# Attention in plain fp32 on half arrays in place of three split products

**Profiler page.** How to read it: one execution, slowest core, us unless ns; L and a number is a source line. 1 busy time by engine, 2 the same in 40 slices (tenths; PEclk the granted TensorE clock), 3 DMA queues, 4 the chain that set the end, 5 groups by cost and what they waited for, 6 DMA issues and landing times.

```text
span 526.9 us, 8483 instructions; the slowest of 8 cores (524.3 to 526.9 us)
## 1 busy us (share of the span) xinstructions
PE 509.2 (97%) x3400; PEld 473.1 (90%) x3400; DVE 396.3 (75%) x542; ACT 358.1 (68%) x610; POOL 22.7 (4%) x33
## 2 busy tenths in 40 slices
PE   4999999999999999999999999999999999999994
PEld 4998888899889998899999999999999878888883
DVE  2976578873388725889688899995887868898873
ACT  5956886643775436856657979894465669898851
POOL 1000001000000000000000130001000000000000
PEclk9989999999999999999999999999999989999998
DMA  8821412110312011131099998878888399999941
GB/s 196 297 78 56 160 40 81 41 40 3 120 40 81 1 71 50 41 121 41 1 282 338 333 336 308 250 267 277 285 261 260 87 314 297 342 346 318 336 156 40
DMA packets 27430, 92.11 MB, mean 175 GB/s; under 512 B 3584, under 2 KB 5120, under 8 KB 27392
## 3 DMA queue, kind: packets, MB, share of 16 engines
q1 hardware_dynamic: 27104, 91.42, 53.2%
q10 hardware_dynamic: 288, 0.16, 0.1%
HBM read 91.04 MB, written 0.52 MB: 174 GB/s over the span
## 4 chain that ended last, share of the span: by engine, by line
PE 78%; DVE 15%; issue 2%; DMA 2%; ACT 2%; SPq 0%; DVEq 0%; ACTq 0%
PE acc L1355 10%; DVE w_lob L833 8%; PE acc L1274 6%; PE acc L1273 6%; PE acc L1275 6%; PE acc L1255 4%; PE acc L1254 4%; PE acc L1253 4%; PE acc L1358 4%; PE acc L1557 3%; PE acc L1558 3%; PE acc L1559 3%; PE acc L1592 3%; PE acc L1590 3%; PE acc L1591 3%; PE acc L1292 2%
## 5 line engine op out<-in xcount | busy, mean ns | idle before, releaser
L833 DVE TENSOR_TENSOR w_lob<-w_rawb,w_hib 128x1024 fp32r<-128x1024 f32 x138 | 163.9, 1231 | 10.7 <-ACT w_hib L516 10.3
L516 ACT ACTIVATE w_hib<-w_rawb 128x1024 fp32r<-128x1024 f32 x138 | 137.6, 1047 | 3.0 <-DMA w_rawb<-in_weights 3.0
L1355 PE MATMUL acc<-h_parts,w_hib 128*128 128x288 f32 x256 | 62.9, 336 | 0.9 <-DVE act_sb L1100 0.9
L1355 PE MATMUL acc<-hidden_parts,w_hib 128*128 128x288 f32 x256 | 63.0, 340 | 0.0
L1358 PE MATMUL acc<-hidden_parts,w_lob 128*128 128x144 f32 x256 | 58.0, 232 | 0.0
L1358 PE MATMUL acc<-h_parts,w_lob 128*128 128x144 f32 x256 | 55.3, 236 | 0.6 <-DVE h_parts L1086 0.6
L1253 PE MATMUL acc<-w_hia,x_gain_parts 128*128 128x256 f32 x192 | 54.5, 284 | 0.0
L1255 PE MATMUL acc<-w_loa,x_gain_parts 128*128 128x256 f32 x192 | 54.3, 283 | 0.0
L1254 PE MATMUL acc<-w_hia,x_gain_parts 128*128 128x256 f32 x192 | 54.3, 283 | 0.0
L605 ACT ACTIVATE logit<-acc,neg_decay_cols,key_scale 128x144 f32<-128x144 f32 x128 | 49.9, 490 | 5.5 <-PE acc L1327 3.4
L1274 PE MATMUL acc<-x_gain_parts,w_hia 128*128 128x512 f32 x128 | 50.1, 391 | 0.0
(11 more groups left out here) (212 smaller groups left out, 1188.2 us busy)
## 6 DMA issues: line engine op xcount, KB each, us to landing
w_rawb<-in_weights SPq DMA_DIRECT2D x138, 512.0 KB, 7.7
w_rawa<-in_weights SPq DMA_DIRECT2D x21, 512.0 KB, 3.3
x_stage<-in_x_t SPq DMA_DIRECT2D x7, 512.0 KB, 10.9
w_vg_raw<-in_w_vg SPq DMA_DIRECT2D x7, 136.0 KB, 11.5
residual<-in_x_own SPq DMA_DIRECT2D x1, 576.0 KB, 6.5
w_rawq<-in_weights SPq DMA_DIRECT2D x1, 512.0 KB, 4.2
gain_row<-in_gain_out SPq DMA_DIRECT2D x1, 512.0 KB, 9.0
out<-y_nat SPq DMA_DIRECT2D x2, 256.0 KB, 2.3
```

What stands on the lines that cost most here:

```text
L516: act.activation(hi[:, :], raw[:, :], ACT.Copy).then_inc(w_hi, 1)
L833: dve.tensor_tensor(lo[:, :], raw[:, :], hi[:, :].bitcast(F32), ALU.subtract).then_inc(w_lo, 1)
L1355: wide = lambda: pe.matmul(dst[:, 0:Q2], hi[:, w], src[:, k * Q2:(k + 1) * Q2], start=first, stop=last)
```

**Starting point.**

| What | Value |
|---|---|
| Time, median of 3 | 530.55 us (529.57 to 555.59) |
| Profiled execution, its own time | 528.67 us |
| Profiled execution, span of the slowest core | 526.9 us |
| TensorE matmuls, busy | 509.2 us (97%) |
| TensorE weight loads, busy | 473.1 us (90%) |
| VectorE, busy | 396.3 us (75%) |
| ScalarE, busy | 358.1 us (68%) |
| Chain that ended last | PE 78%, DVE 15% |

**Computes.**

```python
def fox_attention(h, w_qkv, w_f, b_f, w_o):
    """logit[t,s] = q_t.k_s/sqrt(d) + sum_{s<j<=t} log f_j."""
    q, k, v = jnp.split(h @ w_qkv, 3, axis=-1)          # 16 heads of 64
    log_f = jax.nn.log_sigmoid(h @ w_f + b_f)
    cum = jnp.cumsum(log_f, axis=1)
    logits = jnp.einsum('bqhd,bkhd->bhqk', q_i, k) * scale
    logits = logits + (c_i.transpose(0, 2, 1)[..., :, None] - cum_t[..., None, :])
    p = jax.nn.softmax(jnp.where(mask, logits, NEG_INF), axis=-1)
    o = jnp.einsum('bhqk,bkhd->bqhd', p, v)
    return o @ w_o
# around it: h = h + mixer(rmsnorm(h)); h = h + relu(rmsnorm(h) @ w1)**2 @ w2;
# then a pooling mixer, a second MLP and a last rmsnorm
```

**Patch.** Queries, keys, values and probabilities are kept whole in fp32, and their splits on ScalarE and VectorE go. The scores of each head are one fp32 product with that head's 64 partitions as contraction (a row half of the array); the weighted values and the sums of probabilities are fp32 products with 64 output partitions (a column half). The two heads of a pair stand one after the other in the program. ScalarE no longer packs the sums of the two heads, as they land on their own partitions. VectorE adds the mask to the logits of the last two key tiles. Scores of two key tiles share two PSUM banks, one bank a head. The bank of the second key projection and that of the gate's columns change places.

```diff
 def sums(p):
     pe.wait_ge(sum_step, 3 * p + 3)
-    if p:
-        pe.wait_ge(sum_packed, 2 * p)
-    pe.matmul(bank(7, Q2), ones[:, :], sum_tmp[:, 0:Q2], start=True, stop=True).then_inc(sum_full, 1)
+    if SUM_BANKS[p] in PV_BANKS[:p]:
+        pe.wait_ge(o_done, p)
...
+    for half in range(2):
+        mm = pe.matmul(sum_psum(p)[half * HD:(half + 1) * HD, :], ones[:, 0:HD], sum_tmp[:, half * QN:(half + 1) * QN],
+                       start=True, stop=True)
+    mm.then_inc(sum_full, 1)

 def scores(p):
...
-        pe.matmul(dst, k_hi[:, kt], q_hi[p % 2][:, :], start=True, stop=False)
-        pe.matmul(dst, k_hi[:, kt], q_lo[p % 2][:, :], start=False, stop=False)
-        mm = pe.matmul(dst, k_lo[:, kt], q_hi[p % 2][:, :], start=False, stop=not masked)
-        if masked:
-            m = t - (NT - 2)
-            mm = pe.matmul(dst, ident_r[:, :], mask_r[:, m * Q2:(m + 1) * Q2], start=False, stop=True)
+    for b in range(NT // 2):
+        done = NT // 2 * p + b
+        if b % 2 == 0:
+            pe.wait_ge(k_done, 2 * p + b // 2 + 1)
+        if done >= 2:
+            pe.wait_ge(s_used, 4 * (done - 1))
...
+        for t in (2 * b, 2 * b + 1):
+            for half in range(2):
+                r = slice(half * HD, (half + 1) * HD)
+                mm = pe.matmul(score_psum(t, half), k_sb[r, t * P:(t + 1) * P], q_sb[p % 2][r, :], start=True, stop=True)
         mm.then_inc(s_full, 1)
         if p < PAIRS - 1:
-            key_step(p + 1, 0, t)
+            for k in (2 * b, 2 * b + 1):
+                key_step(p + 1, 0, k)

 def weighted_values(p):
...
-        pe.matmul(out_v, v_hi[:, v], p_hi[p % 2][:, q], start=(t == 0), stop=False)
-        pe.matmul(out_v, v_lo[:, v], p_hi[p % 2][:, q], start=False, stop=False)
-        mm = pe.matmul(out_v, v_hi[:, v], p_lo[p % 2][:, q], start=False, stop=(t == NT - 1))
+        for half in range(2):
+            c, q = t * VQ + p % 2 * P + half * HD, t * Q2 + half * QN
+            mm = pe.matmul(out_v[half * HD:(half + 1) * HD, :], v_sb[:, c:c + HD], logit[p % 2][:, q:q + QN],
+                           start=(t == 0), stop=(t == NT - 1))

 # VectorE, at the head of maximum(p)
+    for t, cols in ((NT - 2, HALO), (NT - 1, QN)):
+        v, m = (a[:, c * Q2:(c + 1) * Q2].rearrange("p (h n) -> p h n", h=2)[:, :, 0:cols] for a, c in (
+            (logit[p % 2], t), (mask_sb, t - NT + 2)))
+        dve.tensor_tensor(v, v, m, ALU.add).then_inc(masked, 1)
...
 # VectorE: v_part, k_part, q_low, prob_part (the low parts) go; ScalarE: q_high, prob_part, pack_sums go
-    dve.tensor_tensor(p_lo[p % 2][:, c], logit[p % 2][:, c], p_hi[p % 2][:, c].bitcast(F32), ALU.subtract).then_inc(p_lo_done, 1)
-    act.activation(p_hi[p % 2][:, c], logit[p % 2][:, c], ACT.Copy).then_inc(p_hi_done, 1)
-    act.activation(sum_own[r, :], bank(7)[r, half * QN:(half + 1) * QN], ACT.Copy).then_inc(sum_packed, 1)
```

More of the change, by code:

```diff
@@ L137, in build @@
         ident = at("ident", [P, P], F32, 0)
-        ident_r = at("ident_r", [P, P], F32R, 512)
         ones = at("ones", [P, P], F32, 1024)
-        mask_r = at("mask_r", [P, 2 * Q2], F32R, 1536)
+        mask_sb = at("mask", [P, 2 * Q2], F32, 1536)
         gain_sb = at("gains", [P, 4 * KD], F32, 3840)
@@ L164, in build @@
         VK = 80 * KB
[L165 to L168, removed]
+        v_sb = at("values", [P, NT * VQ], F32, VK)
+        k_sb = at("keys", [P, T], F32, VK + 16 * KB)
         sq_x = [at(f"x_squares{i}", [P, T], F32, VK + 16 * KB + 4 * KB * i) for i in range(SQ_BUFS)]
@@ L176, in build @@
         vg_hi = at("w_vg_hi", [P, KD * VG], F32R, RA + 4 * KD * VG)
-        mask_f32 = at("mask_f32", [P, 2 * Q2], F32, LP + 33 * KB)
         logit = [at(f"logit{i}", [P, NT * Q2], F32, LP + 9216 * i) for i in range(2)]
-        p_lo = [at(f"p_lo{i}", [P, NT * Q2], F32R, LP + 9216 * i) for i in range(2)]
-        p_hi = [at(f"p_hi{i}", [P, NT * Q2], F32R, LP + 18432 + 9216 * i) for i in range(2)]
         max_tmp = [at(f"max_tmp{i}", [P, NT * Q2 // 2], F32, LP + 18432 + 9216 * i) for i in range(2)]
@@ L184, in build @@
         HT = 189 * KB
-        q_hi = [at(f"q_hi{i}", [P, Q2], F32R, HT + 1152 * i) for i in range(2)]
-        q_lo = [at(f"q_lo{i}", [P, Q2], F32R, HT + 2304 + 1152 * i) for i in range(2)]
+        q_sb = [at(f"queries{i}", [P, QN], F32, HT + 576 * i) for i in range(2)]
         SC = HT + 4608
@@ L190, in build @@
         rstd_row = at("rstd_row", [P, QN], F32, SC + 5760)
-        sum_own = at("sum_own", [P, QN], F32, SC + 6912)
         row_inv = at("row_inv", [P, QN], F32, SC + 7488)
@@ L194, in build @@
         q_half = at("q_half", [P, QN], F32, SC + 8640)
-        q_f32 = at("q_f32", [P, QN], F32, SC + 9216)
         diag = at("rstd_diagonals", [P, 2 * P], F32, SC)
@@ L256, in build @@
         w_hi, w_lo, dn0_used, up1_used, dn1_used = (sem(n) for n in ("w_hi", "w_lo", "dn0_used", "up1_used", "dn1_used"))
-        consts_ready, q_zeroed, e_zeroed = sem("consts_ready"), sem("q_zeroed"), sem("e_zeroed")
+        consts_ready, e_zeroed, masked = sem("consts_ready"), sem("e_zeroed"), sem("masked")
         xg_hi, xg_lo, sq_done, sq_added = sem("xg_hi"), sem("xg_lo"), sem("sq_done"), sem("sq_added")
@@ L264, in build @@
         proj_full = sem("proj_full")
-        v_hi_done, v_lo_done = sem("v_hi_done"), sem("v_lo_done")
-        scale_done, k_hi_done, k_lo_done = sem("scale_done"), sem("k_hi_done"), sem("k_lo_done")
-        q_half_done, q_step, q_hi_done, q_lo_done = (sem(n) for n in ("q_half_done", "q_step", "q_hi_done", "q_lo_done"))
+        v_done = sem("v_done")
+        scale_done, k_done = sem("scale_done"), sem("k_done")
+        q_half_done, q_step = sem("q_half_done"), sem("q_step")
         s_full, s_used = sem("s_full"), sem("s_used")
         max_step, max_done, sub_done, exp_done = sem("max_step"), sem("max_done"), sem("sub_done"), sem("exp_done")
-        p_hi_done, p_lo_done = sem("p_hi_done"), sem("p_lo_done")
-        sum_step, sum_full, sum_packed, inv_done = sem("sum_step"), sem("sum_full"), sem("sum_packed"), sem("inv_done")
+        sum_step, sum_full, inv_done = sem("sum_step"), sem("sum_full"), sem("inv_done")
         pv_full, o_done, o_hi_done, o_lo_done = sem("pv_full"), sem("o_done"), sem("o_hi_done"), sem("o_lo_done")
@@ L299, in build @@
         PROJ = {name: n for n, name in enumerate(proj)}
-        K1_BANK, COL_BANK = 3, 7
+        K1_BANK, COL_BANK = 7, 3
         LATER_V_BANKS = (4, 5, 0, 1, 2, 3, 4, 5)
@@ L316, in proj_bank, with score_psum, sum_psum @@
             return proj_banks[n]
-        PV_BANKS = [6] * (PAIRS - 1) + [4]
+        PV_BANKS, SUM_BANKS = [6] * (PAIRS - 1) + [4], [6] * (PAIRS - 1) + [5]
+        def score_psum(t, half):
+            return bank(t // 2 % 2 * 2 + half)[:, t % 2 * QN:(t % 2 + 1) * QN]
+        def sum_psum(p):
+            return bank(SUM_BANKS[p])[:, QN:Q2]
         O_BANKS, DN0_BANKS = tuple(range(KD)), (6, 7)
@@ L416, in load_unit @@
                     elif b == 3:
-                        sp.wait_ge(s_full, NT * PAIRS)
+                        sp.wait_ge(s_full, NT // 2 * PAIRS)
                     elif b < RING_B - 2:
@@ L436, in _ @@
             sp.dma_start(ident[:, :], ident_in).then_inc(ident_s, 16)
-            sp.dma_start(mask_f32[:, :], mask).then_inc(mask_s, 16)
+            sp.dma_start(mask_sb[:, :], mask).then_inc(mask_s, 16)
             sp.dma_start(bf_sb[:, :], b_f.to_broadcast([P, HEADS])).then_inc(bf_s, 16)
@@ L464, in _ @@
             gp.memset(ones[:, :], 1.0).then_inc(consts_ready, 1)
-            for i in range(2):
-                gp.memset(q_hi[i][:, :].bitcast(F32), 0.0).then_inc(q_zeroed, 1)
-                gp.memset(q_lo[i][:, :].bitcast(F32), 0.0).then_inc(q_zeroed, 1)
             gp.memset(gate_e[:, 0:HEADS], 0.0).then_inc(e_zeroed, 1)
@@ L530, in v_part @@
                     act.wait_ge(pv_full, 2 * q)
-                act.activation(v_hi[:, t * VQ:(t + 1) * VQ], bank(proj_bank(n), VQ), ACT.Copy,
-                               scale=rstd_col[:, t:t + 1]).then_inc(v_hi_done, 1)
+                act.activation(v_sb[:, t * VQ:(t + 1) * VQ], bank(proj_bank(n), VQ), ACT.Copy,
+                               scale=rstd_col[:, t:t + 1]).then_inc(v_done, 1)
             def k_part(p, c):
@@ L536, in k_part @@
                 act.wait_ge(proj_full, n + 1)
-                act.activation(k_hi[:, c * HALF:(c + 1) * HALF], bank(proj_bank(n)), ACT.Copy).then_inc(k_hi_done, 1)
+                act.activation(k_sb[:, c * HALF:(c + 1) * HALF], bank(proj_bank(n)), ACT.Copy).then_inc(k_done, 1)
             def q_halves(p):
@@ L544, in q_halves @@
                 act.activation(q_half[:, :], ps[:, proj_bank(n) * HALF + QN:proj_bank(n) * HALF + Q2], ACT.Copy).then_inc(q_half_done, 1)
[L546 to L552, removed]
             act.dma_start(gain_sb[:, :], gains).then_inc(gains_s, 16)
@@ L574, in _ @@
             split_until(1)
[L575 to L578, removed]
             split_until(2)
@@ L596, in _ @@
```

(167 more changed lines are left out.)

**Effect.** New time over old: 1.0224, so slower.

The changed kernel took 541.46 us (median of 4, 541.16 to 542.39) against 530.10 us for the kernel before (median of 4: the three executions of the table above and one more). Some executions fall into a slower state whatever the kernel, as the one of 555.59 us did, and the ratio leaves them out: 1.0224, 95% interval 1.0206 to 1.0242. The changed kernel is slower by about 12 us.

A forecast was written before the change was run, and what follows sets the result against it. TensorE was taken to bound the attention. Cheaper scores, weighted values and sums save 19 us over 8 pairs, layout changes cost 8 us, net 11 us less: 520 us, with a range of 506 to 546.

The forecast's parts named there:

- The step that failed: In the attention, TensorE is busy without a gap in both stretches, so only its own time per pair of heads counts.
- the likeliest case: For the whole kernel, 520 us, net 11 us less; faster by over 2% was given 0.48.
- The sum for the products: On TensorE, scores, weighted values and sums save 19 us over 8 pairs, layout changes cost 8 us; net 11 us less.
- Weighted values: TensorE's products of the weighted values: 17 x 0.12 = 2.04 us a pair instead of 3.20, 1.16 less.
- Halves that work at once: In the half-array products, one head's second instruction runs beside the other's first: n tiles take 2n + 1 slots of 0.12 us.
- Changes of layout: Between whole and half array, each may empty the pipeline, up to 0.16 us; half taken for 96 changes, 8 us.
- Scores: TensorE's score products, four groups of two tiles a pair: 4 x 0.60 instead of 8 x 0.40 + 2 x 0.13, 1.07 us less.
- The strongest way to the other side: On TensorE, halves don't overlap: scores cost 3.7 us more, weighted values 5.8 more, changes 8 more; 548 us.
- VectorE's mask: In the attention, the mask that VectorE takes on pays nothing directly, as VectorE works half the time.

**Why the prediction was wrong.**

**The main cause of the slowdown was a wait that the change adds, not its arithmetic.** Weighted values and sums of a pair of heads came to share a PSUM bank, so TensorE had to wait, ahead of the weighted values of six pairs, until VectorE had taken the reciprocal of the sums, which stood late in VectorE's order. The trace of the changed kernel shows 13.2 us of idle time there, each gap ending about 0.1 us after the reciprocal. With the reciprocal moved forward in VectorE's order and nothing else changed, the kernel took 522.56 us, on a chip where the kernel before took 528.66 and the changed kernel, which didn't run there, would stand at 1.0224 x 528.66 = 540.5 us. With the wait alone put into the kernel before, that kernel took 578.87 us. A bank of their own for the sums, which would do away with the wait itself, wasn't tried.

**The step that failed** was the first one: that TensorE is busy without a gap, so that only its own time per pair of heads counts and the work of VectorE and ScalarE pays nothing either way. TensorE without a gap described the kernel before. VectorE busy half the time was true of one of the two stretches read for it (20.05 of 40 us), not of the other (23.85 of 30 us). The change makes TensorE wait for VectorE: its weighted values begin with `pe.wait_ge(inv_done, p + 1)`, a line that the excerpt of the diff above doesn't show. That wait was left out of the sum. It could have been bounded blind: the reciprocal ended at 110.67 us in the trace before, and the weighted values of that pair started at 104.25, so 6.4 us a pair. It came to 2.4 us in five of six pairs, as the low parts of queries and keys no longer stood ahead of the reciprocal. The range, 506 to 546 us, held the 541.46 by luck: the one way to a slower kernel that was worked out, halves that don't overlap, didn't happen, and the likeliest case, 520 us, was on the wrong side.

**The sum for the products was right in its sign, and about twice too large.** It said 11 us less; with the reciprocal moved forward, so that TensorE no longer had to wait for it, the kernel gained 6.1 us (528.66 to 522.56). Most of the difference is in the scores.
- *Weighted values*, forecast at 2.04 us a pair instead of 3.20: 2.11 us (3.19 before, 84.17 to 87.36 us in its trace). Right.
- *Halves that work at once*, forecast at 2n + 1 slots of 0.12 us for n tiles: right. With the heads apart a block took 3.63 us instead of 2.11, and the kernel 534.39 us instead of 522.56. The instructions start two at a time, so it is 2n slots and some 0.1 to 0.2 us at the ends.
- *Changes of layout*, forecast at 0.08 us each, half of 0.16: 0.10 us for the matmul next to the group, both into half an array and out of it. The Trainium skill, "TensorEngine Tiling (Array Packing)", section Tiling Modes, Key Properties, says that changing the tiling mode drains the engine, while tiles within a mode work independently; the 0.10 us and the 2.11 against 3.63 us agree with both.
- *Scores*, forecast at 0.60 us for two tiles: 0.69 us, and with two changes 0.89. Before, two tiles took 2 x 0.40 = 0.80 us, or 1.06 with the mask. So the scores are dearer for three groups of four and cheaper for the masked one: 4 x 0.89 = 3.56 us a pair instead of 3 x 0.80 + 1.06 = 3.46. They bring nothing, where 1.07 us a pair less the changes had been forecast. Over 32 groups, 0.89 instead of 0.60 + 2 x 0.08 = 0.76 us is some 4 us of the 5 missing (an estimate). Groups of two tiles are too short to pay for two changes of layout; this is read from the traces, as no run put the scores alone back.

**The strongest way to the other side was named wrongly.** It was that the halves don't overlap (548 us). They do overlap; the time went that way through the wait.

**VectorE's mask** was said to pay nothing. It takes 0.56 us a pair and stood in the chain that led to the reciprocal, so it was probably part of each 2.4 us gap; this was not tried by itself.

**What to carry to other kernels.**

When a change moves two results into one buffer, list the waits that the sharing adds and look up in the trace before when each releaser ends and when its waiter starts; that is a term of the sum like any instruction, even where the releasing engine is idle half the time. An engine that is the bottleneck stays so only while the others deliver in time, and a short instruction placed late in the order of an engine with time to spare can hold it up: moving one of 1.05 us forward was worth 17 us here. Half-array products paid here in blocks of 32 instructions with the halves alternating, and not in groups of eight between two changes of layout.

**What the runs showed of the hardware beyond that.**

A gap of 2.4 us can cost more than itself. After the gap at 106.22 us the 32 instructions of the weighted values took 3.40 us, and the granted clock was 0.72 in the 5 us from 110 us, a mixture of 1.2 and 2.4 GHz; other gaps of the same length left it alone, as the block at 155.20 us took 2.18 us. The five blocks behind gaps of 2.4 us (start, us), from the chain that ended last:

```profile
108.63 3.40 PE acc L1241 x32
155.20 2.18 PE acc L1241 x32
176.92 3.42 PE acc L1241 x32
223.51 2.18 PE acc L1241 x32
245.22 3.46 PE acc L1241 x32
```

In all, the lower clock cost about 4 us in the changed kernel, and 13 us in the kernel before with the wait added, where the gaps were 5.6 to 6.3 us long and all six blocks behind them were slow (4.79 to 5.90 us instead of 3.19).

A gap that the trace puts down to "issue" need not be the engine's own: five of the six gaps carried that name, and all six ended about 0.1 us after a reciprocal on VectorE.
